# Hybrid decoder trunk on eight cores: VectorE's order in the first pass, four norms summed by TensorE alone, and a ring of six slots

### What does this kernel compute?

```python
D_MODEL, BATCH, SEQ, DEPTH = 1024, 8, 4096, 2
def rmsnorm(x, g): return x * rsqrt(mean(x * x, -1) + EPS) * g
def token_mixer(h, ...):
    u = h @ w_in + b_in                        # 1024 -> 2560
    a_val, a_gate, g_b, g_c, v_sc = split(u)   # 512 each
    a = causal_dwconv(a_val * sigmoid(a_gate), conv_a_w) + conv_a_b     # 31 taps
    a = silu(layernorm(a))
    s = g_b * causal_dwconv(g_c * v_sc, conv_b_w)                       # 3 taps
    return concatenate([a, s]) @ w_out
def conv_ffn(h, w_up, conv_f_w, w_down):
    gate, val = split(causal_dwconv(h @ w_up, conv_f_w))                # 3 taps, 2 x 2816
    return (silu(gate) * val) @ w_down
for l in range(DEPTH):
    x = x + token_mixer(rmsnorm(x, mix_norm_g[l]), ...)
    x = x + conv_ffn(rmsnorm(x, ffn_norm_g[l]), ...)
return rmsnorm(x, final_norm_g)
```

### What was edited?

In the first pass, DVE now does `short_taps` of block 0 at unit 6, turns the norm at unit 6 (7 in the first tile, 8 before) and makes h in two runs of 3 and 5 blocks, each ahead of the taps of its unit. The squares and the stats of the second tile's norm move up by one unit. Four norms (the first `n2` of each layer, the last `n1` of each layer) no longer pass through POOL's adds: PE sums the four squares of each half with four matmuls; the very first norm was so already. The zeroing of the long convolution's weights moves in the second layer from ahead of its last input projection to its unit 7. The ring has 6 slots of 2048 columns in place of 5 of 2816, and the down projection's weights come in halves of 1408 columns. The first load of weights waits for the second part of x, and a few stats are placed elsewhere between the matmuls.

```diff
-NSLOT = 5
-SLOT = 2816
+NSLOT = 6
+SLOT = 2048
...
+DIRECT = [("n1", 0)] + [("n2", l * NT) for l in range(L)] + [("n1", (l + 2) * NT - 1) for l in range(L)]
...
+                    r = (l * 8 + u // 2) * 128
+                    src, n = sD[r:r + 128, u % 2 * 1408:u % 2 * 1408 + 1408], 1408
...
             def add_squares(kind, n, hf):
+                if (kind, n) in DIRECT:
+                    return
...
+            pool.wait_ge(s_x0[1], 16)
             resident(0)
...
-                if kind == "n1" and n == 0:
+                if (kind, n) in DIRECT:
                     for c in range(4):
-                        pe.wait_ge(s_sq, 4 * hf + c + 1)
+                        pe.wait_ge(s_sq, SQ0[kind, n] + 4 * hf + c + 1)
                         mm = nc.tensor.matmul(ps[:, bank, :], lhsT=ones1024[:], rhs=sq[:, c, :], start=hf == 0 and c == 0,
                                               stop=hf == 1 and c == 3)
...
-                stat("n2", g, 0)
+                    if oc == (5 if i == 0 else 7):
+                        stat("n2", g, 0)
...
                 for fc in range(NF):
+                    if fc == 11:
+                        W = slot("D", l, i, 2 * oc + 1)
...
-                    if u == (3 if i > 0 else 5) and i + 1 < NT:
+                    if u == (3 if i > 0 else 4) and i + 1 < NT:
                         stat("n1", i + 1, 0)
-                    if u == (5 if i > 0 else 7) and i + 1 < NT:
+                    if u == (5 if i > 0 else 6) and i + 1 < NT:
                         stat("n1", i + 1, 1)
...
-                        if oc == 6:
+                        if oc == (6 if i + 1 < NT else 5):
                             stat("n1", NT + g, 0)
...
-                    first = 0 if i > 0 else 2
+                    first = 0 if i > 0 else 1
...
-                if u >= 6:
-                    short_taps(gA, u - 6)
...
-                    first = 6 if i > 0 else 8
+                    first = 6 if i > 0 else 7
                     if more and u == first:
                         turn("n1", i + 1)
                     glue(i, u)
+                    if u == 6:
+                        short_taps(i, 0)
                     if more and u == first:
                         spread("n1", i + 1)
-                    if more and i == 0 and u >= 8:
-                        apply("n1", i + 1, (u - 8) * 3, 3 if u == 8 else 8)
-                    if more and i > 0 and 6 <= u <= 8:
-                        apply("n1", i + 1, (u - 6) * 3, (3, 6, 8)[u - 6])
+                        apply("n1", i + 1, 0, 3)
+                    if more and u == first + 1:
+                        apply("n1", i + 1, 3, 8)
+                    if u > 6:
+                        short_taps(i, u - 6)
...
                 if l == 0:
-                    clear_weights(1)
                     for u in range(10):
                         glue(2 * NT - 1, u)
+                        if u >= 6:
+                            short_taps(2 * NT - 1, u - 6)
+                        if u == 7:
+                            clear_weights(1)
```

More of the change, by code:

```diff
@@ L120, in _stream @@
                 order += [("O", l, i + 1, u) for u in range(4)]
-            order += [("D", l, i, oc) for oc in range(NCH)]
+            order += [("D", l, i, oc) for oc in range(2 * NCH)]
         if l == 0:
@@ L184 @@
 SQUARE = [(kind, n, c) for kind, n in sorted(SQ0, key=lambda norm: SQ0[norm]) for c in range(4 if kind == "ln" else 8)]
+DIRECT = [("n1", 0)] + [("n2", l * NT) for l in range(L)] + [("n1", (l + 2) * NT - 1) for l in range(L)]
 SUM = {norm: m for m, norm in enumerate(norm for norm in sorted(SQ0, key=lambda norm: SQ0[norm]) if norm[0] != "ln")}
+ADD0 = {norm: 6 * sum(SUM[other] < SUM[norm] and other not in DIRECT for other in SUM) for norm in SUM}
 def build_program():
@@ L220, in build_program @@
         h = [sb(f"h{k}", [128, NCH, T], BF16) for k in range(2)]
-        big = sb("big", [128, NF * T + 3 * 2048 + NSLOT * SLOT], BF16)
+        big = sb("big", [128, NF * T + 3 * 2048 + 14080], BF16)
         o = 0
@@ L351, in used_up @@
                     return s_up, 2 * (NF * g + u) + 2
-                return s_dn, 8 * g + u + 1
+                return s_dn, 8 * g + u // 2 + 1
             sp.wait_ge(s_ain, 20 * NT)
@@ L360, in sp_program @@
                 if i == 0:
-                    n = CAST[kind, l, u]
+                    n = CAST[kind, l, u // 2 if kind == "D" else u]
                     sp.wait_ge(s_cast[n % NCAST], 16 * (n // NCAST + 1))
@@ L369, in sp_program @@
                 else:
-                    src, n = sD[(l * 8 + u) * 128:(l * 8 + u + 1) * 128, :], 2816
+                    r = (l * 8 + u // 2) * 128
+                    src, n = sD[r:r + 128, u % 2 * 1408:u % 2 * 1408 + 1408], 1408
                 k = q % NSLOT
@@ L407, in add_squares @@
             def add_squares(kind, n, hf):
+                if (kind, n) in DIRECT:
+                    return
                 k = SQ0[kind, n] + 4 * hf
-                m = 6 * (SUM[kind, n] - 1) + 3 * hf
+                m = ADD0[kind, n] + 3 * hf
                 a = var_t if kind == "n1" and n < NT else tmp[hf]
@@ L607, in stat @@
                     return
-                pe.wait_ge(s_add, 6 * SUM[kind, n] + 3 * hf - 3)
+                pe.wait_ge(s_add, ADD0[kind, n] + 3 * hf + 3)
                 nc.tensor.matmul(ps[:, bank, :], lhsT=ones1024[:], rhs=sq[:, 3, :], start=hf == 0,
@@ L757, in down @@
                 l, i = g // NT, g % NT
-                W = slot("D", l, i, oc)
+                W = slot("D", l, i, 2 * oc)
                 if oc >= 4:
@@ L766, in down @@
                 for fc in range(NF):
+                    if fc == 11:
+                        W = slot("D", l, i, 2 * oc + 1)
                     if oc == 0:
                         pe.wait_ge(s_g, NF * g + fc + 1)
-                    mm = nc.tensor.matmul(ps[:, oc % 4, :], lhsT=W[:, fc * 128:(fc + 1) * 128], rhs=gbuf[:, fc, :],
+                    mm = nc.tensor.matmul(ps[:, oc % 4, :], lhsT=W[:, fc % 11 * 128:(fc % 11 + 1) * 128], rhs=gbuf[:, fc, :],
                                           start=fc == 0, stop=fc == NF - 1)
@@ L845, in square @@
                         act.wait_ge(s_lnq, 4 * m + d + 1)
-                    elif d % 4 == 3 or SUM[was, m] == 0:
+                    elif d % 4 == 3 or (was, m) in DIRECT:
                         act.wait_ge(s_st, 2 * SUM[was, m] + d // 4 + 1)
                     else:
-                        act.wait_ge(s_add, 6 * SUM[was, m] - 6 + d // 4 * 3 + max(d % 4, 1))
+                        act.wait_ge(s_add, ADD0[was, m] + d // 4 * 3 + max(d % 4, 1))
                 if kind == "ln":
@@ L1266, in dve_program @@
                                     glue(gA, u)
+                                    if u >= 6:
+                                        short_taps(gA, u - 6)
                         if i == 0 and j in (2, 5, 8):
```

### What does the profiler show before the change?

How to read it: one execution, slowest core, us unless ns; L and a number is a source line. 1 busy time by engine, 2 the same in 40 slices (tenths; PEclk the granted TensorE clock), 3 DMA queues, 4 the chain that set the end, 5 groups by cost and what they waited for, 6 DMA issues and landing times.

```text
span 2893.3 us, 44403 instructions; the slowest of 8 cores (2877.1 to 2893.3 us)
## 1 busy us (share of the span) xinstructions
PE 2766.5 (96%) x12872; PEld 1245.3 (43%) x12872; DVE 1992.7 (69%) x2776; ACT 1368.9 (47%) x2747; POOL 1099.0 (38%) x1282
## 2 busy tenths in 40 slices
PE   7999889999999999999999998999999999999997
PEld 3433444444444444444444434344444444444443
DVE  5777768675867667587766737777585867677673
ACT  3555456454544444354543425555454545454452
POOL 2343125434344432434443231344443535344442
PEclk8999989999999999999999999999999999999999
DMA  7777628685766757576675763355464646464553
GB/s 163 131 117 126 125 67 199 187 229 160 211 190 177 210 161 210 157 208 192 179 218 169 212 176 107 121 157 190 153 205 149 208 142 220 140 208 157 196 168 117
DMA packets 122954, 492.78 MB, mean 170 GB/s; under 512 B 12800, under 2 KB 12928, under 8 KB 121216
## 3 DMA queue, kind: packets, MB, share of 16 engines
q1 hardware_dynamic: 101600, 375.63, 40.7%
q0 software_dynamic: 21120, 114.30, 19.7%
HBM read 509.81 MB, written 77.59 MB: 203 GB/s over the span
## 4 chain that ended last, share of the span: by engine, by line
PE 77%; DVE 10%; issue 6%; ACT 3%; DMA 3%; POOL 1%; DVEq 0%; SPq 0%; ACTq 0%; POOLq 0%
PE ps L752 33%; PE ps L769 21%; PE ps L673 15%; PE ps L711 7%; DVE h L1076 3%; DVE big L1194 2%; DVE xb L1076 1%; DMA big<-sU 1%; DVE big L1139 1%; ACT big L927 1%; DMA big<-tw 1%; DVE tmp L1110 1%; ACT L860 1%; DMA big<-sA 1%; PE ps L609 1%
## 5 line engine op out<-in xcount | busy, mean ns | idle before, releaser
L752 PE MATMUL ps<-h,big 128*128 128x512 bf16 x5632 | 1246.0, 380 | 24.7 <-DVE big L1194 18.9
L1194 DVE SCALAR_TENSOR_TENSOR big<-ps,prm_sb,big 128x511 f32<-128x511 f32 (+1 forms) x1408 | 966.2, 744 | 256.4 <-ACT big L927 253.4
L752 PEld LDWEIGHTS ps<-h,big 128*128 128x128 bf16 x5632 | 547.4, 98 | 706.7 <-issue 59.8
L673 PE MATMUL ps<-h,big 128*128 128x512 bf16 x2560 | 596.3, 388 | 40.7 <-DVE h L1076 33.4
L769 PE MATMUL ps<-big 128*128 128x512 bf16 x2816 | 617.9, 379 | 2.5 <-POOL big L474 2.5
L927 ACT ACTIVATE big<-ps,prm_sb 128x512 f32<-128x512 f32 x704 | 477.2, 683 | 1.0
L474 POOL TENSOR_TENSOR big<-big 128x512 bf16<-128x512 f32 x352 | 463.2, 1318 | 15.8 <-ACT big L932 15.2
L516 POOL TENSOR_TENSOR big<-big,fx 128x4 f32<-128x4 f32 x352 | 114.7, 326 | 894.2 <-DVE big L1194 894.2
L769 PEld LDWEIGHTS ps<-big 128*128 128x128 bf16 x2816 | 275.4, 98 | 335.6 <-issue 4.0
L673 PEld LDWEIGHTS ps<-h,big 128*128 128x128 bf16 x2560 | 254.7, 100 | 368.9 <-issue 87.9
L856 ACT ACTIVATE sq<-xb 128x512 bf16<-128x512 f32 x320 | 194.2, 624 | 361.2 <-DVE xb L1180 249.0
(11 more groups left out here) (84 smaller groups left out, 1711.6 us busy)
## 6 DMA issues: line engine op xcount, KB each, us to landing
big<-sU SPq DMA_DIRECT2D x352, 512.0 KB, 4.1
big<-sD SPq DMA_DIRECT2D x128, 704.0 KB, 4.4
big<-sA SPq DMA_DIRECT2D x80, 512.0 KB, 6.3
big<-sO SPq DMA_DIRECT2D x64, 512.0 KB, 4.3
sU<-wU POOLq DMA_DIRECT2D x44, 512.0 KB, 12.8
xb<-xT SPq DMA_DIRECT2D x9, 2048.0 KB, 30.6
xM<-xb POOLq DMA_DIRECT2D x16, 1024.0 KB, 8.1
xb<-xM POOLq DMA_DIRECT2D x16, 1024.0 KB, 7.7
```

Source lines behind the costliest of these rows:

```text
L673: mm = nc.tensor.matmul(ps[:, b + s, :], lhsT=W[:, c, s * 128:(s + 1) * 128], rhs=hb[:, c, :], start=c == 0, stop=c == NCH - 1)
L752: mm = nc.tensor.matmul(ps[:, j % 2 * 2 + s, :], lhsT=W[:, c, s * 128:(s + 1) * 128], rhs=h[1][:, c, :], start=c == 0, stop=c == NCH - 1)
L1194: nc.vector.scalar_tensor_tensor(out=a[:, s, 2 - k:T], in0=ps[:, b + s, 0:T - 2 + k], scalar=pcol(l * PL + P_CFW + 6 * j + 3 * s + k), in1 ...
```

### What were the times without the change?

| What | Value |
|---|---|
| median of three runs | 2898.67 us |
| profiled execution, its own time | 2894.36 us |
| span of the slowest core (core 5) | 2893.3 us |
| PE busy | 2766.5 us (96%), 12872 matmuls |
| DVE busy | 1992.7 us (69%) |
| ScalarE busy | 1368.9 us (47%) |
| POOL busy | 1099.0 us (38%) |
| PE's share of the chain that ended last | 77% |
| mean granted PE clock, core 5 | 0.982 of full speed |

### Did it help?

Run time went down by 1.4%.

The changed kernel takes 0.9861 of the time of the kernel before, with a 95% interval of 0.9838 to 0.9885. It took 2853.3 to 2854.0 us, the kernel before, measured beside it, 2890.6 to 2898.7 us. The two profiled executions have spans of 2893.3 and 2852.5 us, a difference of 40.8 us. Each is the slowest core's; over the eight cores the spans are 2877.1 to 2893.3 us before and 2848.5 to 2852.5 us after, on average 34.5 us shorter.

The account below looks back on a forecast made before the run. PE is busy for 96% of the span, so only its waits and slow stretches can be won: 37 us in the first pass and 2 us at the norms, 39 of 2898.7 us, giving 2859 us, range 2843 to 2880.

Parts of the forecast that it names:

- The waits for h at the turns between tiles end: First pass, tile turns: two pairs of taps moved behind bring the last h about 3.2 us earlier, just ahead of PE.
- The first pass gains 37 us: First pass: some 25.6 us of waits for h at seven turns and about 11 us of slower stretches come back.
- Summing the four norms directly: Four norms' waits for POOL's last add, 12.2 us: direct wins perhaps 6, small matmuls give back up to 5: 2 us.
- Moving the zeroing of weights in the second layer gains nothing: Layer two: the 3.8 us wait goes, but the long convolution then starts late as in layer one; nothing counted.
- The ring of six slots moves nothing: Weight ring: it moves nothing, as PE hardly waits for weights.
- The way to be slower: Shorter tiles: x loads or short gates late, PE stalls 6 us every turn, clock falls; about 2905 us, chance slower 0.03.

### Why was the prediction right in its sum, and where its steps missed?

The forecast was 2859 us in a range of 2843 to 2880 us; the changed kernel takes 2853.3 to 2854.0 us. **The main cause is the order of DVE's work in the first pass**: with that order alone put into the old kernel it took 2864.2 to 2864.8 us, 30 us less, and with it alone taken out of the changed kernel it took 2886.5 to 2890.0 us, 35 us more. In the new order two pairs of taps stand behind the blocks of h that PE waits for, where they stood between them. The last h then comes in time, a tile takes 35.3 us instead of 40.6, and the first pass ends 34.8 us sooner.

*The waits for h at the turns between tiles end, because the last h comes 3.2 us sooner, just ahead of PE.* The waits did end at the six later turns: between 72 and 316 us PE never waits for h. But the waits cost 3.6 us per turn, so 3.2 us alone would have left some of each. Measured within its tile, the last h came 4.8 us sooner (14.3 us after the start of PE's long run, 19.15 us before). The two pairs of taps are 3.0 us of that. The other 1.9 us had no term: before, three multiplies of POOL ran beside blocks of h and each made its block 0.9 us longer, now one does, and the last five blocks took 4.29 instead of 6.18 us. That the wait was closed whole was in this part luck. The margin is one microsecond: with one pair of taps put back ahead of the last blocks of h, the tile took 36.5 us and the kernel 9 us more.

*The first pass gains 37 us: 25.6 of waits and 11 of slower clock.* Close, 34.8 us measured, by two errors that cancel in part. The first turn was counted as gained whole, 5.9 us of waits and 3.7 of slower clock; there 3.1 us of waits stayed, 57 matmuls behind them took 14.22 us against 12.46 at the full clock, and start and first turn together gained 4.6 us. The later turns were counted too low: 20 us of waits and some 7 of clock, where they gained 30.2 us. At one turn of the kernel before no slow stretch followed the wait, and that tile took 38.9 us, 3.6 over 35.3, so the 3.3 us in brackets stand for 3.6 us of time; six of these and five slow stretches of 1.7 us make the 30 us. DVE had room for the shorter tile, as forecast: it is busy for 29.7 of 35 us, and PE waits for nothing else that DVE does in these tiles.

*Summing the four norms directly wins 6 us of waits, gives up to 5 back, and gains 2 us.* Right: the waits behind the last square fell from 3.1 to 1.1 us (from 3.2 to 1.4 at the first), 7.6 us together, and six more matmuls of 0.216 us per norm take 5.2 us of it, which leaves 2.4 us. Putting POOL's adds back cost 5 us, but part of that is a wait of 1.8 to 2.1 us for the first half's sum at its new, earlier place.

*Moving the zeroing of weights in the second layer gains nothing.* Right that the removed wait of 3.8 us returns ahead of the long convolution, but more than it returns: the stretch took 2.3 us longer than with the zeroing put back. In its whole time, 2851.4 to 2853.2 us, the kernel with the zeroing put back can't be told from the changed one.

*The ring of six slots moves nothing.* For the steady tiles that is so: one tile of the first layer's feed-forward part took 167.48 us before and 167.49 us after. But it was an inference from small totals, and it missed one place. PE in the kernel before, late in the first layer:

```profile
1593.56 3.62 PE L752 MATMUL ps<-h,big 128*128 128x512 bf16 x16
1599.74 5.30 PE L673 MATMUL ps<-h,big 128*128 128x512 bf16 x16 [2.56 <-DMA big<-sA]
```

One wait for weights of 2.56 us, and behind it 16 matmuls in 5.30 us instead of 3.62: with them that stretch of the layer was 4.4 us longer than after, most of the 5.1 us by which the first layer's feed-forward part got shorter on the slowest core. It is not the same on all cores. Before, three of the eight had waits for the ring's weights of 3.2 to 4.0 us in all, the longest 2.8 us, and they are the three slowest; in the changed kernel no core waits for the ring. As the metric is the slowest core, this counts, though averaged over the cores this stretch became only 1.4 us shorter. Whether the ring removed these waits stays open, since no run changed the ring alone. What speaks for it: in the kernel with DVE's order undone, which has the new ring and the old tile of 40.6 us, no core has such a wait either.

*The way to be slower, late x or late short gates, with a stall at every turn (2905 us).* It did not come. ScalarE's waits for x all lie in the first tile, 12.6 us in four against 8.0 in three before. That the first h is made 3.9 us sooner does not show in the kernel's time: without the new wait for x at the start it takes 2852.6 to 2854.5 us.

So the sum was 39 us and the two spans differ by 40.8: the first pass gave 2.2 less than its term, the norms 0.4 more, the vanished wait for weights 4.4 that stood in no term, and the zeroing took 2.3 back. These make 39.3, and 1.5 us are not placed. The sum came near through misses that cancel.

### What carries over to other kernels?

On an engine that works in program order, put the results that the bottleneck waits for ahead of those that only a slack engine wants, and count how much slack the last of them then has: here 1.0 us, and 1.6 us of work put back ahead of it cost 9 us in all. A wait of TensorE that recurs costs its bracket, some 0.16 us more for each one, and perhaps a slower stretch behind it (1.7 us here); read the period of the loop, not the sum of brackets. An earlier start or a moved block of work gains only if nothing else bounds the stretch that follows: here the first h came 3.9 us sooner and nothing of it shows in the kernel's time, and the moved zeroing made its stretch 2.3 us longer. Where the metric is the slowest of several cores, look at the others before a difference of two slowest cores is put down to the change: of 40.8 us here 34.5 are common to all.

### What did the runs show of the hardware that was not expected?

**A block of h takes over twice as long beside a multiply of POOL.** Alone, eight blocks of h took 5.39 us, 0.67 us each from start to start. Five take 4.29 us when one POOL multiply runs in the same time and 5.20 us when two do, so each adds about 0.9 us; a block drawn as 0.74 us alone is drawn as 1.64 or 1.65 us when it starts while a multiply of 1.16 to 1.72 us runs, and it ends 0.55 us after that multiply. At the six later turns of the kernel before, the changed kernel and the one with a pair of taps put back, every long block has started so. A block that already runs when the multiply starts keeps its 0.74 us. The Trainium skill ("SBUF — State Buffer", section "Who interferes with whom") says that a VectorE instruction with two inputs in SBUF contends with a GpSimd instruction that reads SBUF, and that the order of issue decides who blocks. The traces agree on both: h is made from two inputs in SBUF, the multiply reads SBUF, and the block that starts second is the long one (1.64 against 0.74 us). This is also why the pair of taps put back cost 1.2 us per turn and not the 0.6 us expected: a second POOL multiply, which in the changed kernel waits for the taps of block 1, had its input by then and ran beside h.

**Short waits in a row did not lower the clock, longer ones did in most cases.** With three waits in a row, drawn as 0.29 us each, the 56 or 57 matmuls behind them took 12.46 us, at five turns and on all eight cores. With waits of 0.28, 1.81 and 1.19 us, 57 took 14.02 to 14.15 us on the core shown of the kernel before, except at one turn, where the same waits were followed by 12.46 us. Each of its eight cores has one such turn among the six later ones, the third, the fourth or the fifth, so what PE waits for does not settle alone what clock it gets. The full pace is that of the 2.4 GHz level; over a tile with a slow stretch the mean granted clock was 0.96 of it, a mix with the lower level, and 1.00 over a tile without waits.
